# GpSimd makes five elementwise steps of the attention stage that VectorE made

## What was changed

GpSimd computes the gates' difference `gt[0] = gt[2] - gt[1]`, adds the mask of the new keys to the second sample group and caps it, multiplies `gt[3]` and `gt[0]` by GLA's keys, and makes gMLP's last product. These five leave VectorE's list, which waits for the difference through `gate_l`; TensorE waits for the key products through `gate_e`. On GpSimd the mask, cap and key products stand ahead of the loads of `bs` and `S0`, and the gMLP product ahead of the store of the GLA state.

```diff
-        gate_l = signal("gate_l")
+        gate_l = signal("gate_l", 2)
-        gate_e = signal("gate_e")
+        gate_e = signal("gate_e", 1 + 2)
...
                 pe.wait_ge(gla_in.sem, gla_in.at(l, 1))
+                pe.wait_ge(gate_e.sem, gate_e.at(l, 3))
                 pe.wait_ge(vn_got.sem, vn_got.at(l, 1))
                 gla_rows(0, 6)
...
-                dve.wait_ge(gate_l.sem, gate_l.at(l, 1))
-                tt(gt[0][:, :, :], gt[2][:, :, :], gt[1][:, :, :], ALU.subtract)
-                dve.drain()
+                dve.wait_ge(gate_l.sem, gate_l.at(l, 2))
...
                 prompt_scores(1)
-                sample_cap(1)
                 dve.wait_ge(gate_e.sem, gate_e.at(l, 1))
-                tt(gt[3][:, :, :], gt[3][:, :, :], Fm[:, GK:GK + GP, :], ALU.mult)
-                tt(gt[0][:, :, :], gt[0][:, :, :], Fm[:, GK:GK + GP, :], ALU.mult)
...
-                dve.drain()
-                tt(Y[:, 2:4, :], Y[:, 2:4, :], Fm[:, MU:MU + 2, :], ALU.mult).then_inc(gm_done.sem, 1)
...
                 pool.dma_start(wsr[:, :, :], ...)
+                pool.wait_ge(gate_l.sem, gate_l.at(l, 1))
+                pool.tensor_tensor(gt[0][:, :, :], gt[2][:, :, :], gt[1][:, :, :], ALU.subtract)\
+                    .then_inc(gate_l.sem, 1)
                 after(off_sum, l, 1)
+                pool.wait_ge(z_got.sem, z_got.at(l, 5))
+                new = z[:, 1, NZ:].rearrange("p (b t) -> p b t", t=TS)
+                pool.tensor_tensor(new, new, new_mask[:, :].unsqueeze(1).to_broadcast([P, 4, TS]), ALU.add)
+                pool.drain()
+                pool.tensor_scalar(sm[1][:, :], z[:, 1, :], TOP_Z, None, ALU.min).then_inc(ss_n.sem, 1)
+                pool.wait_ge(gate_e.sem, gate_e.at(l, 1))
+                for t in (gt[3], gt[0]):
+                    pool.tensor_tensor(t[:, :, :], t[:, :, :], Fm[:, GK:GK + GP, :], ALU.mult).then_inc(gate_e.sem, 1)
...
                 rows_out(kst, k_prompt, k_sample, kv_out)
+                pool.wait_ge(gm_y.sem, gm_y.at(l, 2))
+                pool.tensor_tensor(Y[:, 2:4, :], Y[:, 2:4, :], Fm[:, MU:MU + 2, :], ALU.mult).then_inc(gm_done.sem, 1)
                 after(s_ready, l, 1)
```

## The computation

```python
def mixer(a, w_in, w_out, ..., gla_s0, past_k, past_v):
    gq, gk, gv, gg, glr, mu, mv, sq, sk, sv = split_cols(a @ w_in)
    o_gla, s_gla = gla_mixer(gq, gk, gv, gg, glr, gla_w2, gla_b, gla_nw, gla_s0)
    o_gm, v_gm = gmlp_mixer(mu, mv, gm_ln_w, gm_ln_b, gm_ws, gm_bs)
    o_sb = sb_attend(hs(sq), kk, vv, pos0, sb_b)          # kk, vv: 1024 cached rows and the new ones
    o = jnp.concatenate([o_gla, o_gm, o_sb], axis=-1) @ w_out

def gla_chunked(q, k, v, log_a, s0):      # per chunk, log_a = log_sigmoid(...) / 16
    b = jnp.cumsum(ai, axis=-2)
    q_t = qi * jnp.exp(b)
    k_t = ki * jnp.exp(-b)
    k_end = ki * jnp.exp(b_last - b)
    ...
def gmlp_mixer(u, v, ...):
    s = jnp.einsum('hts,bnshd->bnthd', w, vp) + b_s.T[...]
    return u * s, vn
def sb_block(q, k, v, q_pos, bias):       # stick-breaking attention
    log1m = jnp.where(mask, -softplus(z), 0.0)
    suffix = lax.cumsum(log1m, axis=3, reverse=True) - log1m
    A = jnp.where(mask, jnp.exp(log_sigmoid(z) + suffix), 0.0)
```

## Baseline

| | before |
|---|---|
| median of three runs | 1386.31 us |
| profiled execution | 1388.44 us, span 1386.7 us, granted clock 0.988 |
| PE busy | 1327.9 us (96%) |
| DVE busy | 805.6 us (58%) |
| ACT busy | 586.7 us (42%) |
| POOL busy | 64.6 us (5%) |
| chain that ended last | PE 87%, DVE 5%, DMA 3% |

### Its profile

The page is one execution under the profiler, slowest core; times in us unless marked ns, Lnnn a source line. Parts: engine busy times, 40 slices in busy tenths (PEclk is TensorE's granted clock), DMA queues, the critical chain, the costliest instruction groups (busy, mean ns, idle before and its releaser), DMA issues.

```text
span 1386.7 us, 34431 instructions
## 1 busy us (share of the span) xinstructions
PE 1327.9 (96%) x13990; PEld 1268.5 (91%) x13990; DVE 805.6 (58%) x1178; ACT 586.7 (42%) x965; POOL 64.6 (5%) x141
## 2 busy tenths in 40 slices
PE   6899999999989999999999999999998998999997
PEld 5899999999966899999989999998997687999997
DVE  2555553668894655554465555446789657555544
ACT  2532333443565543333363333345337555333442
POOL 4000000110020000000000000002001000000000
PEclk9999999999999999999999999999999999999999
DMA  9878779789989895568876557987997993655552
GB/s 330 262 231 258 218 243 311 224 252 335 293 257 343 266 312 152 155 179 270 261 232 173 157 167 224 291 259 213 315 333 209 331 325 92 171 163 160 145 161 84
DMA packets 423815, 324.49 MB, mean 234 GB/s; under 512 B 15559, under 2 KB 351719, under 8 KB 423696
## 3 DMA queue, kind: packets, MB, share of 16 engines
q1 hardware_dynamic: 421124, 317.03, 75.3%
q0 software_dynamic: 2272, 5.61, 1.3%
q10 hardware_dynamic: 300, 0.13, 0.0%
HBM read 317.93 MB, written 4.78 MB: 233 GB/s over the span
## 4 chain that ended last, share of the span: by engine, by line
PE 87%; DVE 5%; DMA 3%; SPq 2%; ACT 1%; DVEq 1%; issue 1%; POOL 0%; ACTq 0%
PE PS L604 24%; PE PS L605 23%; PE PS L606 23%; PE PS L632 4%; PE PS L666 2%; PE PS L910 2%; PE PS L667 2%; PE PS L668 2%; PE PS L956 1%; SPq L486 1%; DMA direct<-in_cache_sb_v 1%; DMA raw<-in_ffn_w_in 1%; SPq L453 1%; DVE sm L2000 1%; PE PS L676 1%
## 5 line engine op out<-in xcount | busy, mean ns | idle before, releaser
L1702 DVE TENSOR_TENSOR w_lo<-raw,w_hi 128x1024 fp32r<-128x1024 f32 (+1 forms) x368 | 392.9, 1106 | 446.8 <-ACT w_hi L1315 446.3
L1315 ACT ACTIVATE w_hi<-raw 128x1024 fp32r<-128x1024 f32 (+1 forms) x368 | 337.7, 960 | 657.1 <-PE PS L606 576.5
L604 PE MATMUL PS<-a_hi,w_hi 128*128 128x288 f32 x1760 | 524.1, 298 | 0.4 <-issue 0.4
L605 PE MATMUL PS<-a_lo,w_hi 128*128 128x288 f32 x1760 | 519.2, 295 | 0.0
L606 PE MATMUL PS<-a_hi,w_lo 128*128 128x288 f32 x1760 | 517.5, 294 | 0.0
L604 PEld LDWEIGHTS PS<-a_hi,w_hi 128*128 128x128 f32 x1760 | 329.8, 187 | 3.8 <-issue 3.5
L606 PEld LDWEIGHTS PS<-a_hi,w_lo 128*128 128x128 f32 x1760 | 331.4, 188 | 0.0
L605 PEld LDWEIGHTS PS<-a_lo,w_hi 128*128 128x128 f32 x1760 | 330.4, 188 | 0.7 <-issue 0.5
L605 PE MATMUL PS<-h_lo,w_hi 128*128 128x288 f32 x704 | 208.4, 296 | 0.0
L604 PE MATMUL PS<-h_hi,w_hi 128*128 128x288 f32 x704 | 208.1, 296 | 0.0
L606 PE MATMUL PS<-h_hi,w_lo 128*128 128x288 f32 x704 | 208.0, 296 | 0.0
(11 more groups left out here) (324 smaller groups left out, 1159.4 us busy)
## 6 DMA issues: line engine op xcount, KB each, us to landing
raw<-in_ffn_w_in SPq DMA_DIRECT2D x176, 512.0 KB, 5.0
direct<-in_cond_w SPq DMA_DIRECT2D x240, 256.0 KB, 5.0
direct<-in_cache_sb_k SPq DMA_DIRECT2D x128, 256.0 KB, 4.3
direct<-in_cache_sb_v SPq DMA_DIRECT2D x128, 256.0 KB, 4.6
raw<-in_ffn_w_out SPq DMA_DIRECT2D x64, 384.0 KB, 3.8
raw<-in_mix_w_in SPq DMA_DIRECT2D x48, 512.0 KB, 7.1
raw<-in_ffn_w_out SPq DMA_DIRECT2D x64, 320.0 KB, 4.5
side<-in_cond_w SPq DMA_DIRECT2D x48, 256.0 KB, 5.3
```

What stands on the lines that cost most here:

```text
L604: pe.matmul(out, whi, hi, start=begins and i == 0, stop=False)
L605: pe.matmul(out, whi, lo, start=False, stop=False)
L1315: act.activation(w_hi[:, s, at_:at_ + n], raw[:, s, at_:at_ + n], ACT.Copy)\
L1702: tt(w_lo[:, s, at_:at_ + n], raw[:, s, at_:at_ + n], w_hi[:, s, at_:at_ + n], ALU.subtract).then_inc(lo_done.sem, 1)
```

## Expected

The prediction took VectorE as the bound just after the mixer's input products. A gain limited to 1.5 us a layer, 3.0 us over two layers, led to a forecast of 1383.5 us, range 1379 to 1388.

## On the chip

The edit hardly moved the run time (-0.22%).

| | before | after |
|---|---|---|
| median of 20 runs | 1389.2 us | 1386.17 us |
| ratio after / before | | 0.9978, 95% interval 0.9968 to 0.9988 |
| profiled execution | 1388.44 us, span 1386.7 | 1386.62 us, span 1384.9 |
| DVE busy | 805.6 us | 798.4 us |
| POOL busy | 64.6 us | 81.7 us |

The kernel is 0.22% faster, 3.0 us. Over 20 runs the kernel before has a median 2.9 us above that of its first three, so the ratio is the number to compare with the forecast: 1383.5 / 1386.31 = 0.9980. The two profiled executions are only 1.8 us apart, and single runs of one kernel spread over 9 us, so the 3.0 us stand on the medians and not on this pair of traces. GpSimd is busy 17.1 us more and VectorE 7.2 us less.

A forecast was written before the change was run, and what follows sets the result against it.

The forecast's parts named there:

- The gates' difference brings nothing: On VectorE ahead of its wait for the first offsets, which TensorE delivers at 385.86: moving the difference should gain nothing.
- The gMLP product brings nothing: gMLP's last product comes once TensorE is the bound again, so taking it off VectorE should count nothing.
- The transpose of the weights moves by 1.5 us and is then held by ScalarE's exponential: VectorE's transpose, at 391.92, could start only after ScalarE's exponential, at 390.45: gain limited to 1.5 us a layer.
- An earlier load stream reaches the end: SyncE's cache loads, issued at 401.67, DMA share 1.02 afterwards: an earlier start should shorten the whole, once in each layer.
- GpSimd is done at about 392.2 us, well before TensorE wants the keys: Starting at 386.4, GpSimd needs 2.6 us for cap, 2.8 us for key products; TensorE's new wait is about 393.9.
- What leaves VectorE's list counts at its duration, 1.15 us for the cap and 1.3 us for the keys, up to the ceiling: Between VectorE's scores and transpose, 3.3 us, only 0.7 us stay, so the transpose could start 2.5 us earlier without ScalarE's limit.
- The vn copy: TensorE waits 2.56 us for it before GLA's transposes at 395.43; page weights and the first value chunk come behind those.
- The ceiling in the forecast: ScalarE's exponential of the weights, ending at 390.4, limits the earlier transpose to 1.5 us a layer, 3.0 us in all.
- The strongest other side: GpSimd and VectorE hold each other up, TensorE waits for the keys until 397, time 1390 us; chance of slower 0.13.

## Review

### Why the prediction was right, and where its steps were not

Times in this section are counted from the start of VectorE's first max of sample group 0, unless a row's own time is given. The value chunks are TensorE's products of the page weights with cached value rows; the first of them frees the first slot of the load stream.

The sum of the forecast was 1.5 us in each of two layers, which gives 1383.3 us, and it said 1383.5 us, 2.8 us less than 1386.31 us; measured were 3.0 us less (1386.17 against 1389.2 us, ratio 0.9978). The main cause is the one named: VectorE was the bound between its scores and its transpose of the weights, and that stretch became shorter. With only the second sample group's mask and cap on GpSimd the kernel already had a ratio of 0.9975 to the kernel before, and TensorE's first value chunk came at 21.40 us in the first layer, in place of 22.92 us (21.26 us with the full change). Twice the 1.66 us of the full change is 3.3 us. That the forecast came so close is in part luck: it took the limit of the gain from ScalarE's exponential, while the chunk was held by ScalarE's later list, and it left out TensorE's clock.

- **The gates' difference brings nothing: right.** VectorE runs into its wait for the first offsets 0.76 us earlier, and waits 0.76 us. With only the difference and the gMLP product on GpSimd the ratio was 1.0003 (0.9991 to 1.0014).
- **The gMLP product brings nothing: right,** by the same run. With both steps put back on VectorE and the other steps left on GpSimd the ratio was 0.9978, that of the full change.
- **The transpose of the weights moves by 1.5 us and is then held by ScalarE's exponential: right.** It moved from 14.44 to 12.95 us, 1.49 us, with 1.08 us of idle time before it that the exponential ended.
- **An earlier load stream reaches the end: borne out on the average, not in each stretch.** The stream's issue moved from 24.19 to 22.54 us in the first layer, and the DMA share in the 42 us that follow stayed at 1.02 to 1.03. Over all profiled kernels, two layers each, the last value chunk ended at 68.06 to 70.17 us, mean 68.95, in the six stretches where VectorE's list was not effectively shorter (the kernel before, difference and gMLP alone, keys alone), and at 65.95 to 69.93 us, mean 67.30, in the other ten: 1.6 us earlier, what the first chunk had gained. In twelve of these sixteen TensorE waited for a load of cached values just before that last chunk. But in the second layer of the full change's profiled execution the gain was lost again: the last chunk ended at 69.93 us against 69.44 in the kernel before. There the granted clock was 0.50, the lower level, from 1070 to 1072 us, and the first 64 products of the value chunk took 3.35 us in place of 1.95.
- **GpSimd is done at about 392.2 us, well before TensorE wants the keys: too hopeful.** It stood still between mask and cap, 0.61 us in the first layer and 1.99 us in the second, and the cap took 2.86 us in place of the 2.6 estimated. Counted from the first max, the forecast was 14.7 us; it was 15.1 us in the first layer and 16.5 us in the second (the start of the two products at 1061.11 and their 2.77 us, less 1047.42), where TensorE then waited for GpSimd. It cost 0.07 us: 16.55 us in place of 16.48.
- **What leaves VectorE's list counts at its duration, 1.15 us for the cap and 1.3 us for the keys, up to the ceiling: the step that failed.** The durations hang on what GpSimd does at that moment. With only the key products on GpSimd nothing was gained (ratio 0.9994, transpose at 14.37 us): VectorE's mask add grew from 0.17 to 0.74 us and its cap from 1.15 to 1.83 us beside them. With GpSimd's products and loads held back until VectorE had capped, mask and cap took 0.17 and 0.70 us and the ratio was 0.9971. The forecast did not suffer because the change moves mask and cap as well, so nothing exposed to this is left on VectorE's path in that stretch: the one operation that did grow, the query product in the second layer, 1.30 us in place of 0.74, lay inside the wait for ScalarE.
- **The vn copy, VectorE's copy that TensorE waits for, and then the GLA transposes lead to the value chunks: true before, no longer after.** In the kernel before, ScalarE waited 0.71 us for TensorE's page-weight transposes before it could copy the page weights. With the full change and VectorE's transpose put behind one more pair of scores, the vn copy came 0.8 us earlier and the first value chunk stayed at 21.28 us. ScalarE's list, from the scores' copies to the page weights, has no gap left, and its end sets the chunk. The ceiling in the forecast had nearly the right size, 1.5 us against 1.66, but it was not the one that held the chunk.
- **TensorE's clock, which the forecast left out, has a part in the gain.** In the kernel before, the granted clock was 0.50 in both layers while TensorE made the GLA and page-weight transposes, and they took 3.03 us from first to last; with mask, cap and keys on GpSimd it was 1.00 in both layers, and they took 1.71 us. The clock was 0.50 for most of that work in all six stretches in which TensorE had waited 2.49 us or more before it, and in two of the ten in which it had waited 1.82 us or less. At the higher clock the kernel before would not have had ScalarE's 0.71 us of waiting, so of the 1.66 us a layer about 0.95 us would be left (an estimate from these rows). The whole times point the same way: within the 35 runs of the kernel before that were timed beside the experiments, a run with a mean granted clock higher by 0.001 was some 0.4 us shorter, and the mean over the runs was 0.9850 before and 0.9872 after, which goes with about 1 of the 3.0 us. That the shorter wait is what kept the clock up is not shown.
- **The strongest other side, GpSimd and VectorE holding each other up with 1390 us, is real as a mechanism** and shows in full with the key products alone, but even there it only ate the gain. In the full change it did not reach the end.

The Trainium skill, page "SBUF — State Buffer", section "Who interferes with whom", says that VectorE and GpSimd share one pair of SBUF ports as an exclusive lock; a VectorE operation with two SBUF inputs contends there with a GpSimd operation that reads SBUF, and one in a two-port mode contends too, where whoever issues first has the pair for its whole instruction. By that rule VectorE's mask add, which has two SBUF inputs (0.74 us beside a GpSimd product, 0.17 us alone), cannot end before the product. The trace agrees where only the key products are on GpSimd: the add ended at 389.34 us, the product at 389.29. That the lock lasts for all of GpSimd's recorded duration does not agree: with the full change VectorE's query product, with two SBUF inputs, ran its usual 0.74 us at 387.57 us inside GpSimd's recorded cap of 385.83 to 388.69 us, and in the second layer, where the recorded cap had 2.5 us left at its start, it took only 0.56 us longer. The measurement decides: the recorded span of GpSimd's cap is longer than what it holds up.

The Trainium skill, page "GPSIMD Engine Reference", section "4.1 Engine selection", puts an operation with two inputs at about twice VectorE's time on GpSimd, and calls one with one input "roughly line-rate". The first agrees, 1.41 us against 0.74; the second is not what the cap shows, 2.85 us against 0.70 us.

### What to carry to other kernels

Before you move work from VectorE to GpSimd, list what VectorE will be doing meanwhile: one of its operations that shares the time with GpSimd's can lose as much as the moved ones cost, as here 1.25 of 1.33 us, and a wait that lets GpSimd start later can bring the gain back. Move the operations that are exposed to GpSimd, or keep the two apart, and look for the engine that ends the next wait, since it caps the gain whatever else is moved: here ScalarE's exponential, and behind it ScalarE's own list. Look at TensorE's granted clock before you credit a gain to durations alone. Work moved ahead of a wait for another engine turns into idle time of the same length.

### What the runs showed that was not expected

- VectorE's cap of 128x1040 elements takes 0.70 us with GpSimd at rest, 1.15 us while GpSimd issues its small loads, and 1.83 us beside GpSimd's key products. The group's spread was in the trace before all along (min, median and max in ns):

```profile
L1992 DVE TENSOR_SCALAR sm<-z x4: 702/925/1156, 353.8 to 1061.0; 128x1040 f32<-128x1040 f32 x4
```

- GpSimd paused 0.61 us in the first layer and 1.99 us in the second between the same two operations, and did the same in the kernels with cap and keys alone and with mask and cap alone. Nothing in the profile names what it waited for; it was not followed up.
- With VectorE's transpose of the weights moved later, the kernel was 0.45% faster than before over six runs, which the positions up to the value chunks do not account for. The kernel with the keys held back, timed against the same runs, had a median 0.7 us longer, so most of the excess may be the spread of the runs.
- In the kernels with no gain the second layer's first value chunk was not always at 22.93 us: 22.54 us with difference and gMLP alone and 22.60 us with the keys alone. TensorE's clock fell later there: from 18 to 19 us after the first max the granted clock was 0.72 and 0.58, against 0.50 in the kernel before.
